# An eight-core decoder trunk: fewer barriers, waits for single chunks, and x streamed into the output projection

**Profiler page.** How to read it: one execution, slowest core, us unless ns; L and a number is a source line. 1 busy time by engine, 2 the same in 40 slices (tenths; PEclk the granted TensorE clock), 3 DMA queues, 4 the chain that set the end, 5 groups by cost and what they waited for, 6 DMA issues and landing times.

```text
span 6702.7 us, 71445 instructions; the slowest of 8 cores (6684.5 to 6702.7 us)
## 1 busy us (share of the span) xinstructions
PE 5805.8 (87%) x25888; PEld 2522.5 (38%) x25888; DVE 2466.9 (37%) x3350; ACT 1307.1 (20%) x2020; POOL 392.0 (6%) x746
## 2 busy tenths in 40 slices
PE   3788779999799799999377897799999899899996
PEld 1332334444344344444123222344444344344442
DVE  3425243333422233333333332333333322333334
ACT  1423121111200111111133442111112101111111
POOL 0000000000000000000000000000000000000000
PEclk9887899999999999999787898999999999999998
DMA  4221434444344344444422113344444344344442
GB/s 100 41 50 29 101 54 75 74 75 73 55 78 76 56 74 75 74 75 74 110 46 44 41 20 82 54 75 73 75 73 76 57 76 69 61 75 73 76 73 72
DMA packets 124341, 454.11 MB, mean 68 GB/s; under 512 B 13793, under 2 KB 14049, under 8 KB 123746
## 3 DMA queue, kind: packets, MB, share of 16 engines
q0 software_dynamic: 106848, 389.07, 34.3%
q1 hardware_dynamic: 17154, 60.47, 2.7%
HBM read 817.53 MB, written 20.97 MB: 125 GB/s over the span
## 4 chain that ended last, share of the span: by engine, by line
PE 81%; DVE 7%; ACT 5%; DMA 3%; issue 3%; SPq 1%; ACTq 0%; DVEq 0%
PE ps L691 27%; PE ps L675 27%; PE ps L712 10%; PE ps L650 6%; DVE hT L322 2%; PE ps L497 2%; PE ps L428 2%; DMA xs<-xT 2%; PE ps L626 1%; DVE rstd L319 1%; PE ps L607 1%; ACT sq_58 L308 1%; PE ps L311 1%; PE ps L605 1%; PE ps L516 1%
## 5 line engine op out<-in xcount | busy, mean ns | idle before, releaser
L695 DVE TENSOR_TENSOR xs<-xs,ps 128x512 f32<-128x512 f32 x2048 | 1406.3, 688 | 2254.1 <-PE ps L691 2152.3
L680 ACT ACTIVATE T_59<-ps 128x512 f32<-128x512 f32 x256 | 152.8, 597 | 2426.6 <-PE ps L675 2426.6
L675 PE MATMUL ps<-hT,ws_71 128*128 128x512 bf16 x2048 | 457.0, 382 | 54.6 <-DVE hT L322 54.6
L691 PE MATMUL ps<-RB,ws_67 128*128 128x512 bf16 x2048 | 452.4, 379 | 51.0 <-ACT RB L681 51.0
L675 PEld LDWEIGHTS ps<-hT,ws_71 128*128 128x128 bf16 x2048 | 201.3, 98 | 300.1 <-issue 61.6
L691 PEld LDWEIGHTS ps<-RB,ws_67 128*128 128x128 bf16 x2048 | 198.1, 98 | 300.1 <-issue 65.8
L675 PE MATMUL ps<-hT,ws_68 128*128 128x512 bf16 x1024 | 230.1, 384 | 54.6 <-DVE hT L322 54.6
L311 PE MATMUL ps<-sq_57,ones_44 128*128 128x512 bf16 x208 | 69.3, 411 | 237.7 <-ACT sq_57 L308 231.9
L691 PE MATMUL ps<-RB,ws_72 128*128 128x512 bf16 x1024 | 226.1, 379 | 49.9 <-ACT RB L681 49.9
L680 ACT ACTIVATE T_60<-ps 128x512 f32<-128x512 f32 x256 | 152.8, 597 | 546.6 <-PE ps L675 546.6
L319 DVE RECIPROCAL rstd<-rstd 128x1024 f32<-128x1024 f32 x18 | 118.0, 6553 | 379.9 <-ACT rstd L316 379.9
(11 more groups left out here) (282 smaller groups left out, 6817.8 us busy)
## 6 DMA issues: line engine op xcount, KB each, us to landing
ws_65<-wstream POOLq DMA_DIRECT2D x93, 512.0 KB, 5.1
ws_66<-wstream POOLq DMA_DIRECT2D x93, 512.0 KB, 5.1
ws_67<-wstream POOLq DMA_DIRECT2D x93, 512.0 KB, 5.0
ws_68<-wstream POOLq DMA_DIRECT2D x93, 512.0 KB, 5.0
ws_69<-wstream POOLq DMA_DIRECT2D x93, 512.0 KB, 5.0
ws_70<-wstream POOLq DMA_DIRECT2D x93, 512.0 KB, 5.1
ws_71<-wstream POOLq DMA_DIRECT2D x92, 512.0 KB, 5.0
ws_72<-wstream POOLq DMA_DIRECT2D x92, 512.0 KB, 5.0
```

What stands on the lines that cost most here:

```text
L675: k.mm([lambda e, kc=kc, pt=pt, tg=tg: e.matmul(pt[:], sl[:, kc * 128:(kc + 1) * 128], self.hT[:, kc, tg * 512:(tg + 1) * 512], start=(kc ...
L680: k.op("act", lambda e, pt=pt, tm=tm: e.activation(tm, pt[:], AF.Relu), reads=[pb], writes=[tmb])
L691: k.mm([lambda e, fcl=fcl, pt=pt, tg=tg, dcl=dcl: e.matmul(pt[:], sl[:, fcl * 512 + dcl * 128:fcl * 512 + (dcl + 1) * 128], self.RB[:, ab ...
L695: k.op("dve", lambda e, pt=pt, j=j, tg=tg: e.tensor_tensor(self.xs[:, j, tg * 512:(tg + 1) * 512], self.xs[:, j, tg * 512:(tg + 1) * 512], ...
```

**Timings so far.**

- six runs: 6699.66 to 7771.16 us, median 6810.2
- profiled execution: 6703.83 us
- span of its slowest core (core 6): 6702.7 us
- spans of all cores: 6684.5 to 6702.7 us
- mean granted TensorE clock: 0.940 to 0.943
- busy on core 6: TensorE 5805.8 us, VectorE 2466.9, ScalarE 1307.1

**Task.**

```python
h = rms_norm(x, e_norm_mix)
proj = h @ e_w_in
a = mla_mixer(proj[..., :c1], proj[..., c1:c2], proj[..., c2:c3], cos, sin, ...)
s = sgu_mixer(proj[..., c3:], ...)
x = x + concat(rms_norm(a), rms_norm(s)) @ e_w_out
x = x + sqrelu_mlp(rms_norm(x, mlp_norm[0]), mlp_w1[0], mlp_w2[0])
x = x + short_conv_mixer(rms_norm(x, o_norm_mix), o_w_in, o_conv_w, o_w_out)
x = x + sqrelu_mlp(rms_norm(x, mlp_norm[1]), mlp_w1[1], mlp_w2[1])
return rms_norm(x, final_norm)
```

**Modification.**

`mm` gets an argument `per`, a list of buffers for each matmul of the group; the wait for them stands ahead of that matmul. The matmuls of the input projection, w1, w2, the convolution's projection and both output projections use it for their chunks of `hT` or `RB`. Three barriers go: after `tables`, after the first norm, and at the end of a half. Their place is taken by shared buffer records: whatever lies over `xs` in the input projection now uses the records of the `xs` chunks, and the table work moves over `RB` and uses its records. `load_xs` comes ahead of `tables` and has four semaphores, one for 4 chunks. The barriers around the attention stay. The second `load_xs` goes; the first `out_proj` of a half reads x chunk by chunk through T0 and T1 instead, and writes the sum into `xs`.

```diff
-    def mm(self, fns, reads=(), writes=()):
+    def mm(self, fns, reads=(), writes=(), per=None):
         e = "pe"
         self._deps(e, reads, writes)
-        for fn in fns:
+        for i, fn in enumerate(fns):
+            if per is not None:
+                for b in per[i]:
+                    self._wait(e, b.w)
             ins = fn(self.eng[e])
...
+        if per is not None:
+            reads = list(reads) + [b for p in per for b in p]
         self._commit(tok, reads, writes)
...
-        self.posi = self.sb("posi", [64, TH], I32, XO)
+        self.posi = self.sb("posi", [64, TH], I32, BO)
...
-        self.b_xsio = B("xsio")
-        self.b_cq = [B(f"cq{i}") for i in range(4)]
-        self.b_cqn, self.b_ckvn = B("cqn"), B("ckvn")
-        self.b_vn = [B(f"vn{i}") for i in range(8)]
-        self.b_ug = [B("ug0"), B("ug1")]
+        self.b_xsio = [B(f"xsio{i}") for i in range(4)]
+        self.b_cq = self.b_xs[0:4]
+        self.b_cqn, self.b_ckvn = self.b_xs[4], self.b_xs[6]
+        self.b_cqn2, self.b_ckvn2 = self.b_xs[5], self.b_xs[7]
+        self.b_vn = [self.b_xs[8 + i // 2] for i in range(8)]
+        self.b_ug = [self.b_xs[12], self.b_xs[13]]
...
+        self.load_xs(h)
         self.tables(h)
-        self.load_xs(h)
...
-        k.barrier()
         self.l0_inproj(h)
         k.barrier()
         self.l0_attn(h)
         k.barrier()
-        self.load_xs(h)
-        self.out_proj("e_w_out", 0)
+        self.out_proj("e_w_out", 0, xh=h)
...
             k.dma("sp", [(self.outT[c, :, t0:t0 + TH], T[:])], tb[0], reads=tb, writes=[self.b_out])
-        k.barrier()
...
-        self.k.dma("sp", [(self.xs[:, c, :], self.xT[c, :, t0:t0 + TH]) for c in range(16)], self.b_xsio,
-                   writes=self.b_xs)
+        for b in range(4):
+            self.k.dma("sp", [(self.xs[:, c, :], self.xT[c, :, t0:t0 + TH]) for c in range(4 * b, 4 * b + 4)],
+                       self.b_xsio[b], writes=self.b_xs[4 * b:4 * b + 4])
...
-        bt = self.b_tab
-        k.dma("sp", [(self.posi[:], self.posd[:, t0:t0 + TH].partition_broadcast(64))], bt, writes=[bt])
+        k.dma("sp", [(self.posi[:], self.posd[:, t0:t0 + TH].partition_broadcast(64))], self.b_rb[0], writes=self.b_rb[0:2])
...
-        k.barrier()
...
-    def out_proj(self, wname, layer):
+    def out_proj(self, wname, layer, xh=None):
...
+        stg = [(self.T0, self.b_T0), (self.T1, self.b_T1)]
+
+        def ld(j):
+            T, tb = stg[j % 2]
+            k.dma("sp", [(T[:], self.xT[j, :, xh * TH:(xh + 1) * TH])], tb[0], writes=tb)
+
+        if xh is not None:
+            ld(0)
         for j in range(16):
+            if xh is not None and j + 1 < 16:
+                ld(j + 1)
...
-                      for kc in range(16)], reads=[slb] + self.b_rb, writes=[pb])
+                      for kc in range(16)], reads=[slb], per=[[self.b_rb[kc]] for kc in range(16)], writes=[pb])
...
+                else:
+                    T, tb = stg[j % 2]
+                    k.op("dve", lambda e, pt=pt, j=j, tg=tg, T=T: e.tensor_tensor(self.xs[:, j, tg * 512:(tg + 1) * 512],
+                                                                                 T[:, tg * 512:(tg + 1) * 512], pt[:], ALU.add),
+                         reads=[pb, tb[tg]], writes=[self.b_xs[j]])
...
-                          for kc in range(16)], reads=[slb] + self.b_h, writes=[pb])
+                          for kc in range(16)], reads=[slb], per=[[self.b_h[kc]] for kc in range(16)], writes=[pb])
...
-                             reads=[slb] + self.b_rb[ab:ab + 4], writes=[pb])
+                             reads=[slb], per=[[self.b_rb[ab + f]] for f in range(4)], writes=[pb])
```

More of the change, by code:

```diff
@@ L413, in tables @@
             else:
-                k.op("act", lambda e: e.activation(self.Ctab[:], self.rr[:], AF.Sin), reads=[bt], writes=[self.b_C])
-        k.barrier()
+                k.op("act", lambda e: e.activation(self.Ctab[:], self.rr[:], AF.Sin), reads=self.b_rb[0:8], writes=[self.b_C])
     def l0_inproj(self, h):
@@ L421, in l0_inproj @@
         ar = np.arange
-        for which, cbase, gbase, dst, dstb in ((0, 0, 80, self.cqn, self.b_cqn), (1, 512, 84, self.ckvn, self.b_ckvn)):
+        for which, cbase, gbase, dst, dbase in ((0, 0, 80, self.cqn, 4), (1, 512, 84, self.ckvn, 6)):
             for cc in range(4):
@@ L430, in l0_inproj @@
                                                                         start=(kc == 0), stop=(kc == 15)) for kc in range(16)],
-                         reads=[slb] + self.b_h, writes=[pb])
+                         reads=[slb], per=[[self.b_h[kc]] for kc in range(16)], writes=[pb])
                     k.op("act", lambda e, pt=pt, cc=cc, tg=tg: e.activation(self.cq32[:, cc, tg * 512:(tg + 1) * 512], pt[:], AF.Copy),
@@ L448, in l0_inproj @@
                                                                         start=(kc == 0), stop=(kc == 15)) for kc in range(16)],
-                     reads=[slb] + self.b_h, writes=[ppb])
+                     reads=[slb], per=[[self.b_h[kc]] for kc in range(16)], writes=[ppb])
             self.rope_evac(pa, pab, pbk, pbb, tg, self.krT[:, t0 + tg * 512:t0 + (tg + 1) * 512], [self.b_kr])
@@ L462, in l0_inproj @@
                                                              start=(kc == 0), stop=(kc == 15)) for kc in range(16)],
-                     reads=[s[1] for s in sls] + self.b_h, writes=[pb])
+                     reads=[s[1] for s in sls], per=[[self.b_h[kc]] for kc in range(16)], writes=[pb])
                 i2 = it % 2
@@ L545, in l0_attn @@
                                                              sl[:, kc * 512:(kc + 1) * 512], start=(kc == 0), stop=(kc == 3))
-                      for kc in range(4)], reads=[slb, self.b_ckvn], writes=[pb])
+                      for kc in range(4)], reads=[slb, self.b_xs[6], self.b_xs[7]], writes=[pb])
                 k.op("act", lambda e, pt=pt, tc=tc, hg=hg: e.activation(Vall[:, h * 8 + tc, hg * 512:(hg + 1) * 512], pt[:], AF.Copy),
@@ L571, in l0_attn @@
                                                              self.cqn[:, kc, tg * 512:(tg + 1) * 512], start=(kc == 0), stop=(kc == 3))
-                      for kc in range(4)], reads=[slb, self.b_cqn], writes=[pb])
+                      for kc in range(4)], reads=[slb, self.b_xs[4], self.b_xs[5]], writes=[pb])
                 k.op("act", lambda e, pt=pt, tg=tg, qn=qn: e.activation(qn[:, tg * 512:(tg + 1) * 512], pt[:], AF.Copy),
@@ L580, in l0_attn @@
                                                                             start=(kc == 0), stop=(kc == 3)) for kc in range(4)],
-                         reads=[slb, self.b_cqn], writes=[ppb])
+                         reads=[slb, self.b_xs[4], self.b_xs[5]], writes=[ppb])
                 self.rope_evac(pa, pab, pbk, pbb, tg, qr[:, tg * 512:(tg + 1) * 512], [qrb])
```

34 lines of the change are left out of this document (17 added, 17 removed).

**Estimate beforehand.** TensorE, busy 87% of the span, was taken as the bound, leaving the other 13% to win. The terms 41.5 + 26 + 33.5 + 2 + 2.5 + 4.5 = 110 us came off 6703.8, giving 6594 us, range 6550 to 6675.

**Effect.** New time over old: 0.9835, so faster.

The changed kernel takes 0.9835 of the time of the kernel before (95% interval 0.9794 to 0.9875). Five of its ten executions lie between 6599.5 and 6614.4 us; the other five, like many of before, were disturbed on one or both dies and are left out of every comparison, so that the plain median of 6704.65 us says little. The profiled execution took 6607.9 us (span 6606.9, core 6 again) against 6703.8. The forecast was 6594, in a range of 6550 to 6675.

A forecast was written before the change was run, and what follows sets the result against it.

The forecast's parts named there:

- Squared activation to w2: MLP: three matmuls of w2's first group run while the fourth activation chunk is late, 64 times; 41.5 us gained.
- Norm to matmul: Eight stages: 15 of 16 matmuls of the first group run while VectorE writes normalised chunks; 26 us gained, bounds 26 and 45.
- The choice between 3.2 and 5.6: Gain in us per norm stage: 3.2 if the clock rises as late as before, 5.6 if sparse matmuls raise it beforehand.
- Rival (a): Norm stages: the sparse matmuls between the norms raise the clock; 19 us more gained, 6575 us; chance 0.17.
- First output projection: Both halves: the stall for the second load of x goes, chunk loads hide behind matmuls; 33.5 us gained, bounds 0 and 34.
- The cover of 13.8 us: First output projection: two tiles of matmuls take 13.8 us, longer than a staged chunk's cycle of some 7 to 11 us.
- rival (d): First output projection: staged x chunks become its bound, slower from a landing of 19 us; 6765 us at 23; chance 0.05.
- Second output projection: Both halves: 15 matmuls cover the 1.0 us wait for VectorE's last chunk at its start; 2 us gained.
- Start of half 1: Between the halves: x at 3308.5, then positions and tables, first Square at 3356.8 instead of 3361.24; 4.5 us gained.
- rival (b): Both starts: the positions overtake x and the two starts gain some 41 us in place of 7; 6560 us; chance 0.12.
- Start of half 0: Program start: x asked for first, positions behind it, then tables; squares at 71.6 against 74.1 us; 2.5 us gained.
- Rival (c): TensorE: waits between matmuls cost what the early start wins, or nothing starts early; 6663.5 us; chance 0.1.

The follow-up runs named there:

- the part alone: Kernel before with only one part of the change: per-matmul waits at w2, span 6664.6 us; waits for normalised chunks, 6679.0; x through T0 and T1, 6674.7.
- the run with the added ones: Changed kernel with two unused matmuls added after each of the first 15 matmuls of a group that waits for norms; span 6592.5 us.
- The run with the late prefetch: Changed kernel with the first eight weight tiles asked for only when x has landed, positions still behind x; span 6587.5 us.

**Why the prediction was right, and the step of it that failed.**

The direction, the size and most of the places held: 96 us of 110, the time in the range. The 14 us that are missing are what the start of half 0 lost against its forecast. Two differences that were in no part of the forecast, some 7 us better in half 1's input projection and attention and 6 worse in the last stage, nearly cancel on core 6; that is luck.

- *Squared activation to w2.* Forecast 41.5; TensorE's 64 waits fell by 42.6, and the part alone gave 43.4. The 0.9 us that stay of each gap stayed, 58.3 us in all.
- *Norm to matmul.* Forecast 26 for eight stages; the part alone gave 19.4 in six, 3.2 each. The other two are the input projections: to the reciprocal that follows they took 62.7 and 62.5 us before and 58.7 and 58.6 after, and how much of that is due to the barrier that went there, no run separates. The choice between 3.2 and 5.6 fell on the right row: the clock stayed at 0.50. Rival (a) was wrong about this density of matmuls, and the run with the added ones shows it right about a greater. The Trainium skill's sentence, in "TensorE: Matmul & The Clock Gate", section "What's actually happening", that activity releases the throttle, is borne out by the run with three matmuls per 1.20 us and not by the change with one.
- *First output projection.* Forecast 33.5; 34.3 in the change, 34.2 alone. The cover of 13.8 us held against landings of at most 9.6; rival (d) needed 19.
- *Second output projection.* Forecast 2, together with the norm 4.2 a half; the stages gained 3.2 and 4.6. The two waits went, but no run shows their 2 us apart from the norm's gain.
- *Start of half 1.* Forecast 4.5, measured 5.2 on core 6. Of the whole stretch this is less than the outputs differ from core to core; from the last output's request to the first reciprocal it is 73.6 before and 68.2 after on core 6, and 73.4 and 69.9 as medians of the eight cores, so 3.5 to 5.4. The positions came in behind x on every core (rival (b) is wrong). This agrees with what the Trainium skill, "DMA: Bandwidth & Descriptors", section "Queues, rings and completion order", states: on each DMA engine a queue's descriptors are consumed in ring order. The section promises no order of landing, and here the positions landed last all the same.
- *Start of half 0: the step that failed.* Forecast 2.5 us gained, measured 12.0 lost. The mechanism was right (x first, the positions last, the tables behind them, the squares behind the tables); the term "the weight prefetch in flight at that time makes it later by about the 4.5 us by which it delays the positions" was mis-sized. From x's request to the first use of the positions were 50.6 us, not 36. The small transfer of positions was a poor gauge: it shares the engines only while it lasts, and x shares them until the prefetch is done. The right rows were in the trace of before, though not among the rows that the forecast used: the transfer engines busy 1.05 from 18 to 27 us and 0.53 from 27 to 43, so 9.5 + 8.5 = 18 us of work still ahead, and as an estimate 30.5 + 18 + 1 = 49.5. The run with the late prefetch settles it: 33.4 us for x and the positions, so the prefetch cost some 17 us, not 4.5.
- *Rival (c)* is wrong by the three runs of one part alone.

Two differences were in no part of the forecast, and no run here settles them. The last stage has the same instructions in all of these kernels and took 52.0 to 70.6 us over the cores of the profiles compared here; most of its output transfers land in 2.6 to 2.7 or in 3.6 to 4.0 us each, in a share that changes from core to core, and why is open. And the last part of the attention in half 1 took 364.9 us before and 360.1 after on core 6, but 359.8 and 359.3 before on cores 0 and 3 of the same profile, and 362.1 and 361.1 as medians of the eight; so most of these 5 us of core 6's gain belong to the execution, not to the change.

**What to carry to other kernels.**

A wait for a single chunk is worth only what the waiting engine can do ahead of the last chunk: with matmuls in order that was 3 of 4 or 15 of 16 of one group, and where the waits were met it cost nothing that these runs could see. The finer gain came from asking which part of a record the reader really reads. When a large load is moved ahead of a small one on the same queue, look for who waits for the small one, and size the wait by the work that all queues have still to move, not by what a small transfer suffered. And before a gain of a few us is read from one core, split its stretch where the edit begins, and look at the other cores of the same trace.

**What the runs showed of the hardware that was not expected.**

TensorE stayed at 1.2 GHz for the 19 us in which it ran one matmul per 1.20 us, and rose within that time when it ran three in each 1.20 us. SP's issue of sixteen transfers of 512 KB took 10.84 us before, and 29.19 while the prefetch kept the engines busy; what stands behind them on SP is late by that, too.
